# Difference and first index units completed inside the input projection, kept outside the weight buffers, with two fill banks

**Trace summary.** How to read it: one execution, slowest core, us unless ns; L and a number is a source line. 1 busy time by engine, 2 the same in 40 slices (tenths; PEclk the granted TensorE clock), 3 DMA queues, 4 the chain that set the end, 5 groups by cost and what they waited for, 6 DMA issues and landing times.

```text
span 2107.7 us, 26287 instructions
## 1 busy us (share of the span) xinstructions
PE 2022.2 (96%) x9547; PEld 1658.3 (79%) x9556; DVE 1619.8 (77%) x1982; ACT 1344.3 (64%) x1866; POOL 67.0 (3%) x103
## 2 busy tenths in 40 slices
PE   8878999998899999999999999999999999999998
PEld 7657788886678888888888888888877887787886
DVE  5657678784779999999999999999986656556554
ACT  4444444445548888888888888888865445655443
POOL 0000000000000000000000000001000000000000
PEclk8989999999999999999999999999999999999999
DMA  9923587682159999999999999999986554424551
GB/s 396 361 92 116 191 336 301 259 305 80 60 219 386 369 382 370 380 378 380 384 368 390 367 385 378 390 371 389 402 338 219 181 196 152 153 78 160 180 194 46
DMA packets 83528, 584.01 MB, mean 277 GB/s; under 512 B 9440, under 2 KB 10080, under 8 KB 15184
## 3 DMA queue, kind: packets, MB, share of 16 engines
q1 hardware_dynamic: 71264, 516.98, 63.8%
q0 software_dynamic: 9696, 59.15, 7.4%
q10 hardware_dynamic: 2448, 6.25, 0.9%
HBM read 576.58 MB, written 5.77 MB: 276 GB/s over the span
## 4 chain that ended last, share of the span: by engine, by line
PE 91%; DVE 3%; ACT 2%; DMA 2%; issue 1%; ACTq 0%; POOL 0%; DVEq 0%; POOLq 0%
PE ps L697 28%; PE ps L673 17%; PE ps L675 17%; PE ps L674 17%; PE ps L1007 2%; PE ps L1047 2%; DMA band<-in_band 1%; PE ps L1237 1%; PE ps L1024 1%; PE ps L815 1%; PE ps L884 1%; PE ps L729 1%; PE ps L618 1%; PE ps L867 0%; DVE weights_low L2179 0%
## 5 line engine op out<-in xcount | busy, mean ns | idle before, releaser
L2745 DVE TENSOR_TENSOR weights_low<-ring,weights_high 128x1024 fp32r<-128x1024 f32 x668 | 794.3, 1222 | 50.5 <-ACT weights_high L1859 42.0
L1859 ACT ACTIVATE weights_high<-ring 128x1024 fp32r<-128x1024 f32 x668 | 704.9, 1060 | 79.0 <-PE ps L675 64.7
L1441 ACT ACTIVATE weights_high<-ring 128x1024 fp32r<-128x1024 f32 x298 | 314.2, 1060 | 294.6 <-PE ps L697 210.2
L2179 DVE TENSOR_TENSOR weights_low<-ring,weights_high 128x1024 fp32r<-128x1024 f32 x298 | 362.4, 1223 | 175.5 <-ACT weights_high L1441 173.5
L673 PE MATMUL ps<-weights_high,xt_high 128*128 128x512 f32 x932 | 374.9, 402 | 2.3 <-DVE xt_low L2762 1.2
L675 PE MATMUL ps<-weights_high,xt_low 128*128 128x512 f32 x932 | 364.8, 391 | 0.0
L674 PE MATMUL ps<-weights_low,xt_high 128*128 128x512 f32 x932 | 363.9, 390 | 0.0
L673 PE MATMUL ps<-weights_high,hT_high 128*128 128x512 f32 x688 | 269.0, 391 | 1.2 <-DVE hT_low L2755 1.2
L675 PE MATMUL ps<-weights_high,hT_low 128*128 128x512 f32 x688 | 268.0, 389 | 0.0
L674 PE MATMUL ps<-weights_low,hT_high 128*128 128x512 f32 x688 | 267.9, 389 | 0.0
L697 PE MATMUL ps<-weights_high,xt_high 128*128 128x512 f32 x900 | 254.6, 406 | 0.9 <-ACT xt_high L1460 0.9
(11 more groups left out here) (315 smaller groups left out, 1562.5 us busy)
## 6 DMA issues: line engine op xcount, KB each, us to landing
ring<-in_stream SPq DMA_DIRECT2D x483, 1024.0 KB, 6.7
Z<-in_ada POOLq DMA_DIRECT2D x40, 1024.0 KB, 6.3
Z<-in_ada SPq DMA_DIRECT2D x4, 1024.0 KB, 11.4
result_store<-arena POOLq DMA_DIRECT2D x7, 512.0 KB, 8.6
ring<-in_ada SPq DMA_DIRECT2D x2, 1024.0 KB, 18.3
arena<-in_ada SPq DMA_DIRECT2D x2, 1024.0 KB, 25.6
Z<-in_dil POOLq DMA_DIRECT2D x1, 2048.0 KB, 9.8
Z<-in_na POOLq DMA_DIRECT2D x1, 2048.0 KB, 12.1
```

The lines of the kernel that those rows point to most:

```text
L1441: act.activation(WH[:, p % SPLITS, :], ring[:, chunk % RING, half * PIECE:(half + 1) * PIECE], ACT.Copy).then_inc(hi_ready, 1)
L1859: act.activation(WH[:, slot, :], raw, ACT.Copy).then_inc(m["hi_ready"], 1)
L2179: nc.vector.tensor_tensor(WL[:, p % SPLITS, :], ring[:, chunk % RING, half * PIECE:(half + 1) * PIECE], WH[:, p % SPLITS, :].bitcast(F32), ...
L2745: nc.vector.tensor_tensor(WL[:, slot, :], raw, WH[:, slot, :].bitcast(F32), ALU.subtract).then_inc(m["lo_ready"], 1)
```

**Starting point.**

| what | value |
|---|---|
| time, median of 3 runs | 2112.07 us (2102.65 to 2116.9) |
| the profiled execution's own time; its span | 2109.47 us; 2107.7 us |
| busy: PE, PEld, DVE, ACT, POOL | 96%, 79%, 77%, 64%, 3% |
| chain that ended last: PE, DVE, ACT, DMA, issue | 91%, 3%, 2%, 2%, 1% |
| attention of layer 0, 123 to 191 us: PE, DVE, ACT busy | 52.58, 41.94, 37.74 us of 68 |
| end of the projection of layer 0, 84 to 123 us: PE busy; DMA share | 38.20 us of 39; 0.76 |
| end of the projection of layer 1, 451 to 497 us: PE, DVE, ACT busy | 45.93, 30.95, 21.56 us of 46 |

**Computes.**

```python
    scale = DIFF_D ** -0.5

    def block(blk, qb):
        t, s, mask = chunk_mask(blk, s_len)
        bias = -slopes[:, None, None] * jnp.abs(t[:, None] - s[None, :]).astype(jnp.float32)
        bias = jnp.where(mask[None], bias, -jnp.inf)
        logits = jnp.einsum('bqhcd,bshcd->bchqs', qb, k).astype(jnp.float32) * scale + bias[None, None]
        p = jax.nn.softmax(logits, axis=-1)
        p = p[:, 0] - lam * p[:, 1]
        return jnp.einsum('bhqs,bshe->bqhe', p.astype(v.dtype), v)

    o = sweep_query_blocks(block, q)
...
    w = w_idx.astype(jnp.float32) * (IDX_HEADS ** -0.5 * IDX_DIM ** -0.5)

    def block(blk, qb, qib, wb):
        t, _, mask = chunk_mask(blk, s_len)
        score = jax.nn.relu(jnp.einsum('bqhd,bsd->bqhs', qib, k_idx).astype(jnp.float32))
        score = jnp.einsum('bqhs,bqh->bqs', score, wb)
        score = jnp.where(mask[None], score, -jnp.inf)
        top_val, top_idx = lax.top_k(score, n_sel)
        valid = jnp.isfinite(top_val)
        k_sel = jax.vmap(lambda kk, ii: kk[ii])(k, top_idx)
        v_sel = jax.vmap(lambda vv, ii: vv[ii])(v, top_idx)
        logits = jnp.einsum('bqhd,bqnhd->bhqn', qb, k_sel).astype(jnp.float32) * scale
        dist = jnp.abs(t[None, :, None] - top_idx).astype(jnp.float32)
        logits = logits - slopes[None, :, None, None] * dist[:, None]
        logits = jnp.where(valid[:, None], logits, -jnp.inf)
        p = jax.nn.softmax(logits, axis=-1)
...
        hn = adaln(x, mix_norm_g[l], sh_m, sc_m)
        (a_q, a_k, a_v, b_qd, b_kvd, b_kr, c_q, c_k, c_v,
         c_qi, c_ki, c_wi, d_q, d_k, d_v) = jnp.split(hn @ w_in[l], IN_SPLITS, axis=-1)
...
        y = jnp.concatenate([o_a, o_b, o_c, o_d], axis=-1) @ w_out[l]
        x = x + g_m[:, None, :] * y
```

**Modification.**

- The softmax of A00 and A01 moves up by a group, A10 and A11 are scored in group 4 instead of group 5 and are brought to their probabilities in group 5. Homes: `gate_mix`, `gate_ffn` and `Z`. The gate rows, which were loaded there ahead, are loaded in `attention` of each layer instead.
- The index keys (C3) and index queries (C2) are turned between the pieces of group 5; I00 is scored there and I01 right behind the projection. I10 and I11 are scored among the latent fills at the head of `attention`.
- Fills alternate between bank 7 and bank 5 (C3 and C2 go to banks 2 and 3), and a fill waits for the copy of the fill before it in the same bank. Turned probabilities of block 0 go to one bank, number 4.
- The tables have a load and a semaphore of their own, first in the queue; the wait for the other constants, now four, is VectorE's. The band bias of layer 0 is loaded behind the projection.
- VectorE prepares the index keys ahead of the latent roots, adds I00 ahead of `attention`, and does the selection for block 0 in two halves around the rotary step.

```diff
-FILLED = Order("A0 A1 B0 B1 B2 B3 B4 B5 C3 C2 C0 B6 B7 B8 B9 D0 D1 C1", "N00 N10 N01 N11 L00 L10 L01 L11")
+FILLED = Order("A0 A1 C3 C2 B0 B1 B2 B3 B4 B5 B6 B7 B8 B9 D0 D1 C0 C1", "N00 N10 N01 N11 L00 L10 L01 L11")
+FILL_BANK = {"A0": 0, "A1": 1, "C3": 2, "C2": 3, "B0": 7, "B1": 5, "B2": 7, "B3": 5, "B4": 7, "B5": 5, "B6": 7, "B7": 5,
+             "B8": 7, "B9": 5, "D0": 7, "D1": 7, "C0": 7, "C1": 7}
...
-        first_PR = Z[:, D:2 * D].rearrange("p (u s k) -> p u s k", u=2, s=4)
+        first_PR = {name: home.rearrange("p (s k) -> p s k", s=4) for name, home in (
+            ("A00", gate_mix[:, 0:512]), ("A01", gate_mix[:, 512:1024]), ("A10", gate_ffn[:, :]), ("A11", Z[:, D:2 * D]),
+            ("I00", Z[:, 512:1024]), ("I01", gate_mix[:, 512:1024]))}
...
-        KIREP = xt_words[:, 1280:1536].rearrange("p (b n) -> p b n", b=NB)
-        picks = [xt_words[:, 1536:1792].rearrange("p (i k) -> p i k", i=2),
+        picks = [alibi[:, 1216:1472].rearrange("p (i k) -> p i k", i=2),
...
             for a in range(ADA_EARLY, ADA_MIX):
                 load_ada(a + ADA_RING)
-            pool.wait_ge(lam_exp_in, 1)
-            pool.memset(KI4, 0.0).then_inc(ki_cleared, 1)
+                if a == ADA_EARLY + 7:
+                    pool.wait_ge(lam_exp_in, 1)
...
                             score(layer, "A00")
                         if (q, pair) == (3, 1):
                             score(layer, "A01")
+                        if (q, pair) == (4, 1):
+                            score(layer, "A10")
+                        if (q, pair) == (4, 2):
+                            score(layer, "A11")
                         if (q, pair) == (5, 1):
-                            score(layer, "A10")
+                            fill_index_keys(layer)
+                            fill(layer, "C2")
                         if (q, pair) == (5, 2):
-                            score(layer, "A11")
+                            score(layer, "I00")
+                score(layer, "I01")
...
+            def wait_fill_bank(layer, name):
+
+                names = FILLED.names(layer)
+                same = [n for n in names[:names.index(name)] if FILL_BANK[n] == FILL_BANK[name]]
+                if same:
+                    pe.wait_ge(filled, FILLED(layer, same[-1]))
+
             def turned_tiles(layer, name, sources):
-                if FILLED(layer, name) > 1:
-                    pe.wait_ge(filled, FILLED(layer, name) - 1)
+                wait_fill_bank(layer, name)
                 for i, source in enumerate(sources):
                     for b in range(NB):
                         a = source(b)
-                        m = nc.tensor.transpose(ps[0:a.shape[-1], 7, i * T + b * P:i * T + (b + 1) * P], a, ident[:, :])
+                        m = nc.tensor.transpose(ps[0:a.shape[-1], FILL_BANK[name], i * T + b * P:i * T + (b + 1) * P], a, ident[:, :])
                 m.then_inc(fill_ps, 1)
...
             def fill_index_keys(layer):
+                pe.wait_ge(probs, WEIGHED(layer, "A11"))
                 pe.wait_ge(c_ready, layer + 1)
                 turned_tiles(layer, "C3", [lambda b: KIREP[:, b, :]])
...
                 if tabled:
                     if (layer, n) == (0, 0):
-                        pe.wait_ge(const_in, 16 * N_CONST)
+                        pe.wait_ge(tables_in, 16)
...
                     if u.kind == "I":
-                        lhs, rhs = qk[:, (4 + u.part) * T + q0:(4 + u.part) * T + q0 + P], KI4[:, h, 0:u.nk]
+                        lhs, rhs = index_queries[:, u.part * T + q0:u.part * T + q0 + P], KI4[:, h, 0:u.nk]
...
+                if name == "A11":
+                    pe.wait_ge(filled, FILLED(layer, "B9"))
                 for h in range(4):
                     for kb in range(u.nk // P):
-                        m = nc.tensor.transpose(ps[:, bank + h // 2, (h % 2) * T + kb * P:(h % 2) * T + (kb + 1) * P],
+                        j, at = (0, h * P) if layer < LAYERS and u.b == 0 else (h // 2, (h % 2) * T + kb * P)
+                        m = nc.tensor.transpose(ps[:, bank + j, at:at + P],
                                                 src[:, head_slot(h), kb * P:(kb + 1) * P], ident[:, :])
...
                 fill(layer, "B0")
                 turn(layer, "A01")
                 fill_latent_keys(layer)
+                score(layer, "I10")
                 latent_queries(layer, 0)
+                latent_queries(layer, 1)
+                score(layer, "I11")
                 values(layer, "A01")
-                latent_queries(layer, 1)
                 latent_values(layer, 0)
                 latent_values(layer, 1)
-                fill_index_keys(layer)
-                fill(layer, "C2")
-                score(layer, "I00")
-                score(layer, "I01")
-                turn(layer, "A11")
-                fill(layer, "C0")
-                score(layer, "I10")
-                score(layer, "I11")
                 fill_heads(layer, "B6")
                 fill_heads(layer, "B7")
                 fill_heads(layer, "B8")
                 fill_heads(layer, "B9")
+                turn(layer, "A11")
                 fill(layer, "D0")
                 score(layer, "B00")
                 score(layer, "B10")
                 fill(layer, "D1")
                 values(layer, "A11")
+                fill(layer, "C0")
                 score(layer, "D00")
                 turn(layer, "B00")
                 score(layer, "D10")
...
             const_pairs = [(lam_in, d["lam"].broadcast_to([P, 256]).rearrange("p (l n) -> p l n", l=LAYERS)),
-                           (gate_mix[:, :], d["rows"][0:1, :].broadcast_to([P, D])),
-                           (gate_ffn[:, :], d["rows"][1:2, :].broadcast_to([P, D])),
                            (gdiff[:, :, :].rearrange("p l n -> p (l n)"), d["gdiff"].broadcast_to([P, LAYERS * HD])),
                            (cossin[:, :, :, :].rearrange("p b c n -> p (b c n)"), d["cossin"]),
-                           (alibi[:, 0:1216], d["tables"]), (cmask[:, :], d["cmask"]), (band[:, :], d["band"][0])]
+                           (cmask[:, :], d["cmask"])]
...
                             copy_first_fill(layer, "A1")
-                        if (q, i) == (5, 0):
+                        if (q, i) == (4, 2):
                             probabilities(layer, "A00")
-                        if (q, i) == (5, 1):
+                        if (q, i) == (4, 3):
                             probabilities(layer, "A01")
+                        if (q, i) == (5, 2):
+                            probabilities(layer, "A10")
                         if i == 3:
                             copy_out(q - 1)
+                        if (q, i) == (5, 3):
+                            probabilities(layer, "A11")
+                        if (q, i) == (4, 3) and g == 0:
+                            act.wait_ge(lam_exp_in, 1)
+                            act.activation(lamc[:, 0:4], lamc[:, 4:8], ACT.Exp).then_inc(lam_exp_out, 1)
                     if g == 0 and q == 1:
+                        loads([(alibi[:, 0:1216], d["tables"])], tables_in)
                         loads(const_pairs, const_in)
                     if q == 2:
                         act.wait_ge(sq_ready, SQUARED[t] + 2)
                         loads([(UKV, d["ukv"][layer]), (XN[:, 0, 256:1024], d["uq"][layer])], latent_in)
                 act.wait_ge(gemm_out, gemm_outs(g) + 6)
                 latent_squares(layer)
-                if g == 0:
-                    act.wait_ge(lam_exp_in, 1)
-                    act.activation(lamc[:, 0:4], lamc[:, 4:8], ACT.Exp).then_inc(lam_exp_out, 1)
+                copy_index_keys(layer)
+                copy_fill(layer, "C2")
+                probabilities(layer, "I00")
                 copy_out(GEMM_GROUPS[g] - 1)
...
                 act.wait_ge(fill_ps, FILLED(layer, name))
                 kind, i = name[0], int(name[1])
                 scale = HD ** -0.5 if name in ("C0", "D0") else 1.0
-                act.activation(QK[kind][:, i * 512:(i + 1) * 512], ps[:, 7, :], ACT.Copy, scale=scale).then_inc(filled, 1)
+                to = index_queries if name == "C2" else QK[kind][:, i * 512:(i + 1) * 512]
+                act.activation(to, ps[:, FILL_BANK[name], :], ACT.Copy, scale=scale).then_inc(filled, 1)
...
                 u, n = UNIT[name], place(layer, name)
                 par = n % 2
-                before = {"I00": "A00", "I01": "A01", "I10": "A10", "I11": "A11"}.get(name, SCORED.names(layer)[n - 2])
-                if n >= 2 and name not in ("A10", "A11"):
-                    old = UNIT[before]
-
+                if name == "I01":
+                    act.wait_ge(combined, COMBINED(layer, "A01"))
+                elif n >= 2 and u.kind not in "AI":
+                    old = UNIT[SCORED.names(layer)[n - 2]]
                     if old.kind == "I":
                         act.wait_ge(idx_added, INDEXED(layer, old.name))
```

(96 more changed lines are left out.)

4 lines of the change are left out of this document (2 added, 2 removed).

**Outcome.** Faster: a run takes 1.7% less time than it did.

The changed kernel takes 2074.41 us (median of 4 runs, 2072.74 to 2077.26), the kernel before 2109.82 us in the same comparison: a ratio of 0.9834, 95% interval 0.9812 to 0.9856, 35 us or 1.7% faster. The forecast was 2093 us with a range from 2082 to 2108 us, so the direction held and the size did not; the outcome that came, faster by over 1%, had been given a chance of 0.42, less than the 0.54 for within 1%.

What follows compares the result with a forecast made beforehand. TensorE was taken to bound the kernel, with only its idle time counting. The terms 9 + 2 x (7 - 2 - 1) gave 17 us to 20 us faster, likeliest 2093 us, range 2082 to 2108 us.

Steps and rivals of the forecast that it cites:

- The constants' wait of layer 0: Layer 0's projection: TensorE's 7.58 us idle for constant loads vanishes, with slow matmuls behind it; 9 of about 10.5 us.
- crowded transfers: Layer 0, stage before the first score: full of transfers, so modulation weights may hold VectorE a little instead.
- Waits in the head: Head of each attention: TensorE's waits for the fill bank, index keys' copy and latent copy shrink; 7 us per layer.
- that of the second bank: Head of attention: a second bank takes most of 3.3 us that fills wait for the one bank's copies.
- The clock in the head: Head of attention: no term in the sum; slower matmuls were priced only behind layer 0's constant loads, about 3 us.
- What comes back: Projection: moved index fills and I00's score wait for A11's softmax, index keys and their copy; 2 us per layer, besides VectorE's order.
- the rotary step: Attention: VectorE's selection now precedes it and latent heads wait on it; the order may cost 1 us per layer.
- The crowded ScalarE queue: Group 5: two softmaxes, squares and copies could delay weight splits; with rotary late and constants' wait turned to weights, 2116 us.

**Why the prediction was right in direction and wrong in size.**

In what follows, the head of an attention stage runs from its first fill to the mask of B00, its first latent score, and the tail from there to the first matmul of the output projection; the end of the projection is what stands ahead of the head, from the A01 score on.

The main cause of the 35 us is that the head of each attention stage shrank from 33.1 to 15.0 us: 9.3 us are idle time of TensorE that went, about 5.5 us are the same matmuls at a faster clock, and 3.3 us are work that only moved elsewhere. Added part by part to the kernel before: with the loads alone changed it went from 2112.19 to 2102.71 us; with a second PSUM bank for fills as well, to 2087.92 us; with the softmax of the difference units and the index units moved forward too, and VectorE's order changed with them, that is the whole change, to 2074.41 us. These are three comparisons, in which the kernel before took 2112.19, 2110.74 and 2109.82 us. So the loads gave 7 us by their ratio and 9.5 us by the medians, the bank 14 to 15 us and the moved units 13.5 to 14 us; the intervals of the ratios leave each of these uncertain by 4 to 7 us, an estimate from the intervals of the runs. What a part is worth depends on what stands around it: taken out of the changed kernel, the bank cost 7 to 9.5 us and the index units 13 to 17 us. The softmax moved without the index units showed no gain (2091.49 us, 2086.20 to 2096.97, against 2087.92 us), though one of a few us could hide in that scatter.

**The constants' wait of layer 0, forecast at 9 of 10.5 us: right, it was 10 us.** TensorE had waited 7.58 us for the last of eight constant loads and then worked at the lower clock. The stretch from the first fills to the end of the A01 score went from 27.85 to 16.59 us, 11.3 us; the changed kernel reached the stretch 1.3 us later, which leaves 10 us. That crowded transfers would hold VectorE was worth about 1 us: with the loads alone changed, the stretch took 17.81 us, with one wait of 0.85 us for weights.

**Waits in the head, forecast at 7 us a layer: mis-sized, they were 9.3 us.** The prediction took 6.6 us from the three longest rows of TensorE's waits and added 0.4 us for the rest. In each head TensorE had stood idle for 10.5 us, in eleven gaps that each ended with a copy of ScalarE; 1.2 us are left. The term that was too small is above all that of the second bank. It was given most of 3.3 us a layer, for the copies of the heads, or under 7 us in all; put on top of the loads it was worth 14 to 15 us. One bank had tied every fill to the copy before it: with the fills of the changed kernel back in one bank, TensorE waited 5.9 us in the head of layer 0 instead of 1.2 us, of which 2.0 us were for the copies of the heads.

**The clock in the head: the step that failed, by leaving it out.** The prediction priced the clock behind the one long wait of layer 0 and not behind the short ones. Its sum has nothing for them; it took TensorE's matmuls as unchanged and only idle time as a gain. Ahead of attention the granted clock was 1.00, the level of 2.4 GHz. In the head TensorE was idle for 10.5 of 33.1 us, in gaps of 0.5 to 1.7 us, and the mean clock was 0.83, with stretches at 0.50, the level of 1.2 GHz: 16 index matmuls took 3.75 us there, and 2.02 us at the upper level. Busy time in the head fell by 8.8 us with the change. About 3.3 us of that is work that went elsewhere (2.7 us more busy time at the projection's end, 0.6 us for a fill that now stands in the tail), so some 5.5 us a layer, 11 us in all, are the clock. With the loads and the second bank alone, where no unit moved, the same matmuls of layer 0's head were busy for 17.47 us instead of 22.55 us, 5.1 us less. That the clock is a cost beside the waits was shown by filler matmuls alone, put into the gaps of the kernel before: the waits for copies stayed, the clock of layer 0's head stayed at 1.00, the head went from 33.07 to 29.15 us and the kernel from 2112.19 to 2105.31 us (ratio 0.9958, 0.9940 to 0.9976). By the Trainium skill, "TensorE: Matmul & The Clock Gate", Part 1, the clock takes just these two values. The trace agrees, 3.75 us against 2.02 us for the same matmuls.

**What comes back, forecast at 3 us a layer (2 us in the projection, 1 us for the rotary step): about right in sum, wrong in place.** TensorE was to wait in the projection for the softmax of A11 and for the index keys. It did not: the end of layer 0's projection grew by 1.8 us while 2.7 us of work moved in and 0.9 us of an older wait went, and layer 1 was alike. The crowded ScalarE queue, by which the kernel might have ended slower, was busy for 21.71 of 33.91 us and not late. The rotary step cost 0.3 us. Instead the tail took back 4.1 us in layer 0 and 1.0 us in layer 1, 0.6 us of each for the fill that moved there.

In layer 0 the rest of it is the clock: TensorE was idle for 4.4 us in the tail, as before, but busy for 34.67 instead of 30.48 us, at 0.87 instead of 0.97. The same tail in layer 1, at 1.00, was busy for 30.22 us, 0.4 us less than before. There the idle time grew, from 4.5 to 5.9 us, and this goes with VectorE: with the head at half its length it had still the selection, the index sums and the squares to do, and arrived last. It was busy for 15.9 of the 17 us from 484 to 501 us; ScalarE waited for its row maxima of B00, and TensorE for the copy behind them. Two views of the changed kernel's timeline there, first VectorE and ScalarE, then TensorE, with the idle time ahead of an instruction and its releaser in brackets:

```profile
497.75 1.81 DVE L2448 TENSOR_REDUCE nmax<-ps 128x4 f32<-128x512 f32 x2
498.53 0.37 ACT L1778 ACTIVATE arena<-ps,nmax 128x128 f32<-128x128 f32 x1 [4.06 <-DVE nmax L2448]
```

```profile
500.57 0.66 PE L902 MATMUL ps<-unit,arena 128*128 128x128 f32 x4 [1.77 <-ACT xt_words L1689]
```

The copy is that of D1, the second fill of the banded heads, which stands in ScalarE's queue behind the softmax of B00. With the loads and the second bank alone TensorE waited for the same copy, 2.7 us in layer 0 and 1.8 us in layer 1. With the fills of the changed kernel back in one bank, and its heads 7 us longer, there was no such wait. So it comes with the short head.

So the sum was to be, in the prediction's terms: 10 us for the constants; in each layer 9.3 us of waits and 5.5 us of clock in the head, and 0.95 us of the older wait at the projection's end; less 3.9 us for the two tails and 2.5 us behind layer 1's attention. That is 35 us, where the prediction had 9 + 2 x 4 us. What it left out, the clock in the heads, is 11 us of the 18 us between the two.

Why a fill waits for the copy of the one before: all fills start at the first column of their bank, so the next one would overwrite what ScalarE has still to read. By the Trainium skill, "PSUM — Partial Sum Buffer", on bank collisions, two engines are to be kept apart by bank and quadrant rather than by address, so that by it other columns of the same bank would not have freed the fill either. No run here tried them.

**What to carry to other kernels.**

Where TensorE hands short pieces to ScalarE through one PSUM bank, add up all the gaps and not the longest rows, and price them twice: as idle time (9.3 us of a head here), and as the slower clock of what stands between them (5.5 us); compare one form of matmul there and in a dense stretch. A second bank was worth having in either order of the work (14 to 15 us in the old, 7 to 9.5 us in the new), while fillers gave back only the clock (7 to 9 us). Before shortening one engine's chain by half, add up the busy time of the others over the new length: here VectorE became the last to arrive, and the tails took back 5.1 us.

**What the hardware showed that was not expected.**

In the heads of the kernel before many short gaps went with a clock of 0.83 although none was longer than 1.74 us, and filling them held it at 1.00. The low clock did not keep to the gaps that came before it: where it falls decides what it costs. Two heads with the same 5.1 us of idle time, in the kernel with the loads and the second bank alone, ran at 1.00 in layer 0 and at 0.93 in layer 1. In the changed kernel the head of layer 0 was almost without idle time and at 1.00. The tail behind it ran at 0.57 for 12 us, from about the time of a wait of 1.78 us, and the same tail in layer 1, which had a wait of 1.77 us at the same place, did not:

```profile
130.25:137.00 6.75, 5.61 (x42) 5.04 (x39) 6.47 (x14) 2.79 (x11) 1.18 (x1) 1.00 0.46 155
137.00:149.00 12.00, 10.72 (x52) 8.62 (x53) 8.71 (x21) 5.51 (x21) 1.01 (x1) 0.57 0.00 1
149.00:169.00 20.00, 18.00 (x135) 13.50 (x135) 11.90 (x31) 12.97 (x38) 0.00 (x0) 1.00 0.00 1
```

Behind layer 1's attention the changed kernel had fallen back by 3.7 us some 50 us later, of which 2.5 us were left at the end, and there too the clock was low in places: 0.91 over 17.6 us where it had been 1.00. The largest piece is a gather of 32 matmuls, the same in both kernels, which took 3.84 us before and 6.37 us after; 1.0 us of that went into a shorter wait behind it. In the kernel with the index units back behind the projection these 32 took 3.84 us, and in the two others with a shorter head (loads and banks alone; one bank again) 4.98 and 5.01 us. Their rows, before and after:

```profile
607.73 3.84 PE L1266 MATMUL ps<-arena,XN 128*128 128x128 f32 x32 [0.19 <-DVE arena L2774]
```

```profile
572.10 6.37 PE L1284 MATMUL ps<-arena,XN 128*128 128x128 f32 x32
```

Why the clock fell in one of two nearly equal stretches was not tried, and stays open. Each kernel was profiled in one execution, so that no run shows whether such a fall comes back at the same place.
